# Attention of the second latent pair and of the context moved into phases beside the experts

### Which function is being tuned?

```python
# D_MODEL 1024, SEQ 512 latent tokens, CTX_LEN 256, DEPTH 2, 8 heads of 64 over 2 kv heads
# PEER: 8 heads, top 16 of 128 x 128 experts, chunks of 128 tokens
for l in range(DEPTH):
    need_ctx = l < DEPTH - 1
    h = _rmsnorm(x, g_norm1[l]) * (1.0 + sc1) + sh1
    p = h @ w_in[l]
    q = _axial_rope(_rmsnorm(p[..., Q0:K0].reshape(B, S, N_HEADS, HEAD_DIM), q_gain[l]))
    ...
    k_all = jnp.concatenate([kc, k], axis=1)          # 256 context + 512 latent keys
    v_all = jnp.concatenate([vc, v], axis=1)
    y_att = _latent_attention(q, k_all, v_all)        # softmax(q k^T / 8) v, blocks of 128 queries
    y_sc = _short_conv(p[..., SC0:HY0], sc_conv_w[l])
    y_hy = _hyena(...)                                # two long convolutions
    x = x + gt1 * _merge(p[..., GT0:], y_att, y_sc, y_hy, w_br_att[l], w_br_sc[l], w_br_hy[l], w_out[l])
    if need_ctx:
        yc_att = _attend(qc, kc, vc)                  # context queries see the 256 context keys
        ...
        ctx = ctx + cgt1 * _merge(...)
    h2 = _rmsnorm(x, g_norm2[l]) * (1.0 + sc2) + sh2
    f = _peer(tok, peer_wq[l], peer_subkeys[l], peer_u[l], peer_v[l])
    x = x + gt2 * f
# _peer: e = indices of 16 experts per token and head, g = softmax of their scores
#   a = gelu(sum_d u_tab[e] * h);  out = sum over heads and k of (g * a) * v_tab[e]
```

### What does the change do?

`phase_attention` keeps only the first latent pair (tiles 0 and 1), and stores the later queries, all keys and all values to DRAM while it runs. A new `phase_attention_beside` loads them back and does attention of one later pair of tiles, a head and a tile at a time, in 22 steps with a share of experts in each. It runs ahead of each `phase_later_beside`, which now begins at expert 62 (or 40 past its old start for the context) and ends where it did. The merge reads the attention output from DRAM as before; the new phase writes it there in place of `phase_first`.

```diff
--- before.py
+++ after.py
@@ -1406,16 +1406,20 @@
     return [(c.io["w_in"][layer][b], KD) for _, _, b in conv_jobs()]
 
 
-def phase_attention(c, layer, full, lay):
+def attention_kept(nc, layer, width):
+
+    return [nc.dram_tensor(f"later_{name}{layer}", (P, *shape), F32).ap()
+            for name, shape in (("q", (PAIRS, width)), ("k", (KV_HEADS, T_ALL)), ("v", (NT, P)))]
+
+
+def phase_attention(c, layer, lay, stores):
 
 
 
     nc = c.nc
     qT, kT, vN, prob, pT, yT = lay.qT, lay.kT, lay.vK, lay.prob, lay.pT, lay.yT
     nmax, rsum, rinv = (c.at(lay.soft_at + 0.25 * i, 4) for i in range(3))
-    groups = [(pair, qs, range(NT)) for pair in range(PAIRS) for qs in ((0, 1), (2, 3))]
-    if full:
-        groups += [(pair, (4, 5), range(NT_LAT, NT)) for pair in range(PAIRS)]
+    groups = [(pair, (0, 1), range(NT)) for pair in range(PAIRS)]
     units = [(g, i) for g in range(len(groups)) for i in range(2)]
     n_units = len(units)
 
@@ -1426,6 +1430,7 @@
             "scores_ready", "max_ready", "exp_done", "probs_ready", "probs_turned", "turned_kept",
             "values_summed", "y_kept", "dve_steps"))
         ring = SplitRing(c, ph, conv_blocks(c, layer)[:0 if lay.apart else 4])
+        stored = ph.sem("later_stored")
 
         def kv(pair):
             return 2 * pair // (HEADS // KV_HEADS)
@@ -1433,6 +1438,9 @@
         @ph.block.sync
         def _(sp):
             ring.load(sp, None)
+            for dst, src in stores:
+                sp.dma_start(dst, src).then_inc(stored, 16)
+            sp.wait_ge(stored, 16 * len(stores))
 
         @ph.block.gpsimd
         def _(pool):
@@ -3093,6 +3101,139 @@
             experts.start_vector(dve)
 
 
+def phase_attention_beside(c, n_keys, experts, first, last, kept, y_kept):
+
+
+
+
+    nc = c.nc
+    W, n_units = GROUP_W, 2 * HEADS
+    kT, vK, qT, yT = c.at(168, KV_HEADS, T_ALL), c.at(174, NT, P), c.at(177, PAIRS, W), c.at(96, PAIRS, W)
+    prob, pT = [c.at(at, T_ALL) for at in (124, 132)], c.at(189, 2, NT, W)
+    nmax, rsum, rinv = (c.at(181 + 0.25 * i, 4) for i in range(3))
+    width, skip = n_keys * P, (NT - n_keys) * P
+    pieces = [range(0, min(4, n_keys))] + ([range(4, n_keys)] if n_keys > 4 else [])
+    each = len(pieces)
+    LEAD, TAIL = 2, 4
+    steps = range(-LEAD, n_units + TAIL)
+    share = Share(experts, first, last, steps=len(steps))
+    with Phase(nc, gathers=True) as ph:
+        q_in, k_in, v_in, scored, maxed, exped, inverted, normed, turned, turned_kept, summed, y_done, stored = (ph.sem(x) for x in (
+            "q_landed", "k_landed", "v_landed", "scores_ready", "max_ready", "exp_done", "sums_inverted", "probs_ready",
+            "probs_turned", "turned_kept", "values_summed", "y_kept", "y_stored"))
+
+        def pair(u):
+            return u // 4
+
+        def kv(u):
+            return 2 * pair(u) // (HEADS // KV_HEADS)
+
+        def rows(u):
+            return (TOP, BOTTOM)[u // 2 % 2]
+
+        def ends_head(s):
+            return s >= 4 and s % 2 == 0 and s - 4 < n_units
+
+        @ph.block.sync
+        def _(sp):
+            q_kept, k_kept, v_kept = kept
+            for dst, src, landed in ((qT, q_kept, q_in), (kT[:, :, 0:width], k_kept[:, :, skip:], k_in),
+                                     (vK[:, 0:n_keys], v_kept[:, NT - n_keys:], v_in)):
+                sp.dma_start(dst, src).then_inc(landed, 16)
+            sp.wait_ge(y_done, HEADS)
+            sp.dma_start(y_kept, yT).then_inc(stored, 16)
+            sp.wait_ge(stored, 16)
+
+        @ph.block.gpsimd
+        def _(pool):
+            for i in range(len(steps)):
+                share.gpsimd(pool, i)
+
+        @ph.block.tensor
+        def _(pe):
+            def turn(u, j):
+                pe.wait_ge(normed, u + 1)
+                if u:
+                    pe.wait_ge(turned_kept, each * (u - 1) + j + 1)
+                if j:
+                    pe.wait_ge(y_done, u // 2)
+                for i, kt in enumerate(pieces[j]):
+                    at = (2 + j) * 512 + i * P
+                    last = nc.tensor.transpose(c.psum[:, at:at + P], prob[u % 2][:, kt * P:(kt + 1) * P], c.ident[:])
+                last.then_inc(turned, 1)
+
+            for i, s in enumerate(steps):
+                share.tensor(pe, i)
+                if ends_head(s):
+                    h = (s - 4) // 2
+                    pe.wait_ge(turned_kept, each * (2 * h + 2))
+                    pe.wait_ge(v_in, 16)
+                    if h:
+                        pe.wait_ge(y_done, h)
+                    for kt in range(n_keys):
+                        last = nc.tensor.matmul(c.psum[rows(2 * h), 1536:1536 + W], vK[:, kt, kv(2 * h) * HD:(kv(2 * h) + 1) * HD],
+                                                pT[:, h % 2, kt], start=(kt == 0), stop=(kt == n_keys - 1))
+                    last.then_inc(summed, 1)
+                if 0 <= s - 2 < n_units:
+                    turn(s - 2, 0)
+                if 0 <= s < n_units:
+                    if s == 0:
+                        pe.wait_ge(q_in, 16)
+                        pe.wait_ge(k_in, 16)
+                    else:
+                        pe.wait_ge(exped, s)
+                    q = slice(s % 2 * P, (s % 2 + 1) * P)
+                    for lo, hi in ((0, min(512, width)), (512, width)):
+                        if hi > lo:
+                            last = nc.tensor.matmul(c.psum[:, lo:hi], qT[rows(s), pair(s), q], kT[rows(s), kv(s), lo:hi],
+                                                    start=True, stop=True)
+                    last.then_inc(scored, 1)
+                if 0 <= s - 2 < n_units and each == 2:
+                    turn(s - 2, 1)
+
+        @ph.block.vector
+        def _(dve):
+            for i, s in enumerate(steps):
+                share.vector(dve, i)
+                if 0 <= s - 1 < n_units:
+                    u = s - 1
+                    dve.wait_ge(scored, u + 1)
+                    nc.vector.tensor_reduce(nmax[:, u % 4:u % 4 + 1], c.psum[:, 0:width], AX.X, ALU.max, negate=True).then_inc(maxed, 1)
+                if 0 <= s - 2 < n_units:
+                    u = s - 2
+                    dve.wait_ge(exped, u + 1)
+                    nc.vector.reciprocal(rinv[:, u % 4:u % 4 + 1], rsum[:, u % 4:u % 4 + 1]).then_inc(inverted, 1)
+                    dve.wait_ge(inverted, u + 1)
+                    nc.vector.tensor_scalar(prob[u % 2][:, 0:width], prob[u % 2][:, 0:width], rinv[:, u % 4:u % 4 + 1], None,
+                                            ALU.mult).then_inc(normed, 1)
+
+        @ph.block.scalar
+        def _(act):
+            for i, s in enumerate(steps):
+                share.scalar(act, i)
+                if 0 <= s - 1 < n_units:
+                    u = s - 1
+                    act.wait_ge(maxed, u + 1)
+                    if u >= 2:
+                        act.wait_ge(turned, each * (u - 1))
+                    nc.scalar.activation(prob[u % 2][:, 0:width], c.psum[:, 0:width], ACT.Exp, bias=nmax[:, u % 4:u % 4 + 1],
+                                         accum_out=rsum[:, u % 4:u % 4 + 1]).then_inc(exped, 1)
+                if ends_head(s):
+                    h = (s - 4) // 2
+                    act.wait_ge(summed, h + 1)
+                    nc.scalar.activation(yT[rows(2 * h), h // 2], c.psum[rows(2 * h), 1536:1536 + W], ACT.Copy).then_inc(y_done, 1)
+                if 0 <= s - 2 < n_units:
+                    u = s - 2
+                    h, q = u // 2, slice(u % 2 * P, (u % 2 + 1) * P)
+                    if h >= 2:
+                        act.wait_ge(summed, h - 1)
+                    for j, piece in enumerate(pieces):
+                        act.wait_ge(turned, each * u + j + 1)
+                        nc.scalar.activation(pT[:, h % 2, piece[0]:piece[-1] + 1, q],
+                                             c.psum[:, (2 + j) * 512:(2 + j) * 512 + len(piece) * P].rearrange("p (x q) -> p x q", q=P),
+                                             ACT.Copy).then_inc(turned_kept, 1)
+
+
 def phase_final(c, out):
 
     nc, io = c.nc, c.io
@@ -3164,37 +3305,43 @@
         phase_mod(c, 0, lay)
         phase_norm1(c, 0)
         phase_qkv(c, 0, True, lay)
-        phase_attention(c, 0, True, lay)
+        later = slice(GROUP_W, T_ALL)
+        att_kept = attention_kept(nc, 0, T_ALL - GROUP_W)
+        phase_attention(c, 0, lay, list(zip(att_kept, (lay.qT[:, :, later], lay.kT, lay.vK))))
         phase_conv_branches(c, 0)
         for length in (L_LAT, L_CTX):
             for order in range(2):
                 phase_spectrum(c, 0, length, order, lay)
                 phase_long_conv(c, length, order, lay, Share())
-        later = slice(GROUP_W, T_ALL)
         h_kept = nc.dram_tensor("later_h0", (P, KD, T_ALL - GROUP_W), F32).ap()
         ys_kept = [nc.dram_tensor(f"later_y0_{br}", (P, KB_BR, T_ALL - GROUP_W), F32).ap() for br in range(3)]
         experts = Experts(c, 0, range(NT), (4, 4, 4, 4, 4, 4))
```

(17 more changed lines are left out.)

### What does the profiler show before the change?

The page is one execution under the profiler, slowest core; times in us unless marked ns, Lnnn a source line. Parts: engine busy times, 40 slices in busy tenths (PEclk is TensorE's granted clock), DMA queues, the critical chain, the costliest instruction groups (busy, mean ns, idle before and its releaser), DMA issues. The chain is left out here.

```text
span 5214.2 us, 66316 instructions
## 1 busy us (share of the span) xinstructions
PE 3760.7 (72%) x22176; PEld 2005.4 (38%) x22176; DVE 3536.1 (68%) x7189; ACT 2117.9 (41%) x5510; POOL 2401.2 (46%) x1707
## 2 busy tenths in 40 slices
PE   6899878767776577767587688668867766655554
PEld 2678337733333143333122255256833333211111
DVE  7532444487887778877557778764478888777776
ACT  5332103444444444444343445225444445434343
POOL 5112005566665466655333355212756665444443
PEclk8999888888888788888798899889988888777776
DMA  6011104599999999999999899832599999999998
GB/s 245 20 37 45 41 16 152 179 402 411 396 411 398 391 411 410 405 402 385 397 397 359 346 358 387 345 146 91 164 373 416 410 398 407 401 420 413 412 418 337
DMA packets 276195, 1636.17 MB, mean 314 GB/s; under 512 B 30212, under 2 KB 44612, under 8 KB 103564
## 3 DMA queue, kind: packets, MB, share of 16 engines
q0 software_dynamic: 184320, 1342.26, 63.1%
q1 hardware_dynamic: 91532, 289.66, 15.2%
HBM read 1609.68 MB, written 22.12 MB: 313 GB/s over the span
## 5 line engine op out<-in xcount | busy, mean ns | idle before, releaser
L531 POOL DMA_INDIRECT arena<-in_uv,arena x1280 | 1504.7, 1176 | 1680.1 <-PE psum L576 1197.9
L576 PE MATMUL psum<-arena 64*64 64x512 f32 x10240 | 1592.6, 749 | 867.8 <-ACT arena L555 842.4
L691 DVE SCALAR_TENSOR_TENSOR arena<-arena 128x1024 f32<-128x1024 f32 x1280 | 1747.5, 1365 | 643.1 <-DMA arena<-in_uv,arena 587.7
L1569 PE MATMUL psum<-view_at,view_at 128*128 128x256 f32 (+1 forms) x7968 | 1257.8, 313 | 139.2 <-POOL view_at L267 74.9
L1569 PEld LDWEIGHTS psum<-view_at,view_at 128*128 128x128 f32 x7968 | 1104.6, 199 | 555.0 <-issue 383.6
L267 POOL TENSOR_TENSOR view_at<-view_at,view_at 128x1024 fp32r<-128x1024 f32 x376 | 800.9, 2139 | 931.1 <-ACT view_at L360 589.6
L576 PEld LDWEIGHTS psum<-arena 64*64 64x64 f32 x10240 | 388.6, 157 | 1729.0 <-ACT arena L555 1143.5
L544 ACT ACTIVATE arena<-arena 128x1 f32<-128x1 f32 x1280 | 256.2, 200 | 1804.6 <-DVE arena L691 1764.9
L555 ACT ACTIVATE arena<-arena 128x64 f32<-128x64 f32 x1280 | 445.3, 348 | 88.0 <-PE psum L576 46.5
L548 ACT ACTIVATE arena<-arena 128x1 f32<-128x1 f32 x1280 | 377.1, 295 | 46.4
L360 ACT ACTIVATE view_at<-view_at 128x1024 fp32r<-128x1024 f32 x320 | 284.3, 890 | 211.6 <-DMA view_at<-in_w_in 114.5
(11 more groups left out here) (273 smaller groups left out, 3519.5 us busy)
## 6 DMA issues: line engine op xcount, KB each, us to landing
view_at<-in_w_in SPq DMA_DIRECT2D x180, 512.0 KB, 7.8
view_at<-in_w_mod SPq DMA_DIRECT2D x48, 1024.0 KB, 12.0
view_at<-in_w_br SPq DMA_DIRECT2D x120, 256.0 KB, 4.8
view_at<-in_w_out SPq DMA_DIRECT2D x40, 512.0 KB, 6.5
view_at<-in_wq SPq DMA_DIRECT2D x40, 512.0 KB, 8.5
arena<-in_uv,arena POOLq DMA_INDIRECT x1280
arena<-mod_rows SPq DMA_DIRECT2D x13, 512.0 KB, 9.3
arena<-in_keys SPq DMA_DIRECT2D x40, 128.0 KB, 8.6
```

What stands on the lines that cost most here:

```text
L531: nc.gpsimd.indirect_dma_start(out=self.slots[i % self.ring], out_offset=None, in_=self.table, in_offset=bass.IndirectOffsetOnAxis(ap=self ...
L576: last = nc.tensor.matmul(self.c.psum[tokens, at:at + 512], self.diag[rows, k % 4], self.slots[k % self.ring][rows, D + h * 512:D + (h + 1 ...
L691: nc.vector.scalar_tensor_tensor(out=self.junk, in0=self.slots[i % self.ring][:, 0:D], scalar=1.0, in1=self.h2_turned if i % 2 else self.h ...
L1569: last = nc.tensor.matmul(c.psum[:, at + lo:at + hi], a[:, k], b[:, k, lo:hi], start=(k == 0 and i == 0), stop=(k == kt - 1 and i == 2))
```

### How fast was the old version?

| what | value |
|---|---|
| measured time, median of 3 | 5206.3 us (5200.1 to 5215.45) |
| the profiled execution's own time; its span | 5216.02 us; 5214.2 us |
| busy over the span | PE 72%, DVE 68%, ACT 41%, POOL 46% |
| mean granted TensorE clock | 0.855 of full speed |
| HBM | 1609.68 MB read, 313 GB/s over the span |
| 200:300 us (attention, layer 0) | PE 80.35, DVE 70.33, ACT 64.33 us of 100; DMA share 0.05 |
| 3500:3600 us (attention, layer 1) | PE 79.30, DVE 63.49, ACT 60.35 us of 100; DMA share 0.00 |
| 1200:1300 us (merge beside experts) | PE 73.29, DVE 79.97, ACT 44.93, POOL 64.10; DMA share 1.02, 417 GB/s |
| 4900:5000 us (experts alone) | PE 55.22, DVE 69.89, ACT 42.04, POOL 45.84; DMA share 1.01, 421 GB/s |

### What was expected?

Transfers were taken to pace the expert stages, attention to stand alone ahead of them, and ScalarE to be tight in the new steps. 5206 - 110 exposed gain + 90 given back = 5186 us, range 5120 to 5265.

### Did it help?

The kernel now needs 1.7% more time.

The changed kernel takes 5294.3 us (5280.49 to 5300.53), the kernel before in the same runs 5204.61 us. The ratio is 1.0166, interval 1.0139 to 1.0193: slower by 1.7%, some 86 us.

What follows compares the result with a forecast made beforehand.

Steps and rivals of the forecast that it cites:

- What bounds the stages: Mixing stages: attention stands alone, transfers idle; expert stages: transfers are full (DMA share 1.01) and set the pace.
- The exposed gain: Attention removed from the exposed stages: layer 0 drops 69 us, layer 1 44 us, about 110 us gained.
- The work inside a step: New phases: ScalarE tight at 7.3 us before waits, 9 us a step; about 30 us lost per latent phase, 15 context.
- the allowance: New phases: at 2.54 us an expert, 62 experts in 22 steps allow 7.1 us a step, 40 allow 4.6.
- the ends: New phases: 10 us lost for some 6 MB of extra traffic and phase ends.
- The rival that it named: New phases: expert weighing and summing queue in series with attention, 10.5 and 6.5 us steps, 5270 us; chance of slower 0.33.
- The squeezed merges: Compressed merge phases: less slack on TensorE, some 5 us lost.

### Why was the prediction wrong?

The forecast was 5186 us, slightly faster; the change made the kernel 1.7% slower, 5294 us.

**The main cause.** Attention cost more inside the expert steps than it had cost standing alone. With the later attention left out of the new phases, and all else of the change kept, the kernel took 5154 us (ratio 0.9887), so this attention costs about 145 us there (1.0166 - 0.9887, of 5205). The three new phases are longer by the same 145 us with it than without it. Moving it out of the exposed stages (those that run without experts beside them) saved 102 us. The squeeze of the merge phases behind it, which now have fewer experts beside them, costs another 41 us: that squeeze alone, on the kernel before, took 5254.6 us, ratio 1.0078. From 5205 these three lead to 5205 - 102 + 41 + 145 = 5289, for 5294 measured.

**What bounds the stages: right.** The forecast was that transfers set the pace among experts, that attention stood alone ahead of them, and that with attention in an expert step the attention would take longer than the transfers. With experts alone, or attention left out, the DMA share is 0.98 or more. In the new phases it fell to 0.81, and that is where the 145 us lie.

**The exposed gain: right, slightly too large.** About 110 us were forecast, at 5.5 us for a tile of a head pair. Measured were 63 us in layer 0 and 39 in layer 1, 102 us. The price was read a little high: in layer 1 of the kernel before, the 16 such units took the 81 us that the forecast itself names, 5.1 us each.

**The work inside a step: the failed step.** The forecast made ScalarE the tight engine, gave it 7.3 us of work in a full step, and went on: "I estimate 9 us a step", and so 30, 30 and 15 us lost. ScalarE's work was priced well: it was busy for 105.3 us in 15 units, 7.0 us each. But TensorE, which the forecast didn't price in the step, was busy for 115.7 us, 7.7 each, at 0.80 of its full clock. The two hand over several times in each unit, and both wait. Latent units took 9.9 us and context units 6.0, and the three phases took 208, 142 and 205 us where the same experts alone took 151, 99 and 151: 58 + 44 + 53, about 154 us for 75.

The length of a unit is not all of it. With 9.9 and 6.0 us put into the forecast's own sum, 16 units over the 7.1 and 4.6 us that it allowed them, the loss would be 45 + 45 + 22 = 112 us. Some 11 us more come from the allowance, since an expert alone takes 2.43 us and not 2.54. The remaining 30 us or so lie outside the 16 units, in the first and last steps of the phases and in their ends. Of these the forecast had 10 for the ends, as a term of its own, and nothing for the steps.

The rival that it named, weighing and summing of experts in series with the attention chain, gave 10.5 and 6.5 us a step and 138 us lost in these phases. That was nearer by far, and I should have taken it as the likely case. With 92 experts in place of 62 and 60 in place of 40 beside the attention, a latent unit grew by 2.1 us for each expert added, near the 2.2 us that ScalarE's 0.85 and TensorE's 1.4 (55.7 us of sums for 40 experts) make in series, an estimate. This fits the rival; no run isolates it.

**What is in that chain.** With tanh, which needs no table load beside the GELU, in place of the exponential, 90 loads vanished and the kernel took 5222 us (ratio 1.0026): about 73 us, half of the 145. TensorE's clock among the units rose with it from 0.80 to 0.89, so these 73 us are the loads and what their waits did to TensorE together. The Trainium skill (ScalarE: Activation LUTs, What ACT_TABLE_LOAD costs) gives 1283 ns for the load itself, and the trace agrees: 1283 ns each, 133 of them ahead of the GELU for 88 before. That page adds some 1380 ns of drain to every switch, an estimate of 90 x 1.38 = 124 us more on top of the loads. The measurement says otherwise here: an activation ended at 1077.51 us, the load stood at 1077.53 and the exponential at 1078.83, with no such gap, and the 73 us measured are less than the 115 us of the loads alone. The same page (Rules for kernel authors) advises to do all of one table set before switching; by that rule, a softmax between GELUs, a head and a tile at a time, is the costly order, and the trace agrees: 45 of the 48 exponentials of the new phases had a table load of their own.

With the second group of turned probabilities ahead of the scores in every second step, so that ScalarE's last copy needn't wait for the scores, the kernel took 5260 us (ratio 1.0095), 37 us less. With both edits it took 5216 us (ratio 1.0019), no measurable gain over tanh alone: the two overlap. TensorE was then busy for 109 of 129 us and VectorE for 103. How much of the last 70 us or so is TensorE's work and how much is waiting stays open.

**The squeezed merges: mis-sized.** Five microseconds were forecast for the merges and 10 for traffic and phase ends. The 10 were about right: without their attention the three new phases took 9 us more than the same experts alone. The five were not: the squeeze cost 41 us. Most of it lies in the two latent merges, 19 and 15 us, where the weights had to pass beside 174 experts in place of 236; the context merge, beside 192 in place of 232, lost 1 us. In layer 0's latent merge 384 GB/s were moved for 402, and ScalarE's wait for one group of weight blocks rose from 18.3 to 74.6 us. In the context merge that wait rose as well, from 30.2 to 70.4 us, at no cost in time, so it isn't shown to be the cause, which stays open. What is shown is that spare TensorE time alone, by which the forecast went, didn't price it.

**More room in the steps.** With 92 and 60 experts beside the attention, the kernel took 5262 us (ratio 1.0088), 41 us less than with 62 and 40 but still slower than before the change. Each expert added 2.1 us to a unit and brought 2.43 us of transfers, so a longer step makes up little.

### What carries over to other kernels?

Work moved under a transfer-bound loop is free only if the longest chain of a step, with every hand-over between engines in it, is shorter than the step's transfers. Busy shares don't show that: here VectorE, ScalarE and TensorE were 64%, 71% and 78% busy in the first new phase's units, and the DMA share still fell to 0.76. Before moving work, price every engine in a step, count the hand-overs and the table loads that alternation brings (here 90 loads, and 73 us less without them), and batch by function or keep to one table. A phase that gives up part of its cover is to be priced too, by squeezing it alone: 41 us here, with none of the moved work in it.

### What was not expected of the hardware?

Four score matmuls took 1.55 us in one unit of the changed kernel and 2.92 us in the next; the granted clock of the two stretches was 1.00 and 0.53, the full 2.4 GHz and nearly the lower 1.2 GHz. TensorE had just sat idle for 3.33 us, waiting for ScalarE's exponential, before the slow ones. The experts' sums (L576) show the same: sixteen matmuls took 3.69 us behind a wait of 2.69 us, and 1.95 us with none.

```profile
1064.60 3.69 PE L576 MATMUL psum<-arena 64*64 64x512 f32 x16 [2.69 <-ACT arena L555]
...
1072.15 1.55 PE L3188 MATMUL psum<-arena 64*128 64x512 f32 x4
...
1074.00 1.95 PE L576 MATMUL psum<-arena 64*64 64x512 f32 x16
...
1079.87 2.92 PE L3188 MATMUL psum<-arena 64*128 64x512 f32 x4 [3.33 <-ACT arena L3219]
```

The clocks of the stretches with the score matmuls are the column before the last two:

```profile
1071.50:1074.00 2.50, 2.50 (x11) 1.29 (x11) 0.93 (x3) 1.06 (x3) 0.20 (x1) 1.00 1.04 393
1079.50:1083.00 3.50, 3.13 (x6) 1.44 (x6) 1.57 (x9) 0.81 (x3) 0.80 (x1) 0.53 0.95 318
```

So a wait in this chain could be paid twice, first as idle time and then as slower matmuls behind it. That the wait brings the lower clock is read from this order; no run varied it alone. The mean clock of the whole phase was 0.80 with the table loads and 0.86 without them. Experts alone ran at a lower clock still, 0.74, and yet the transfers were full (DMA share 0.98): there the low clock cost nothing that shows. Also, tanh needed no table load between GELUs, and the exponential one each way.
